# Other places for two kinds of transposes, another engine for the last roots, and smaller first loads in a decoder layer on eight cores

**Profile.** How to read it: one execution, slowest core, us unless ns; L and a number is a source line. 1 busy time by engine, 2 the same in 40 slices (tenths; PEclk the granted TensorE clock), 3 DMA queues, 4 the chain that set the end, 5 groups by cost and what they waited for, 6 DMA issues and landing times.

```text
span 1063.4 us, 17090 instructions; the slowest of 8 cores (1061.0 to 1063.4 us)
## 1 busy us (share of the span) xinstructions
PE 1016.2 (96%) x5910; PEld 496.8 (47%) x5910; DVE 588.9 (55%) x1230; ACT 373.3 (35%) x579; POOL 106.9 (10%) x161
## 2 busy tenths in 40 slices
PE   9999998899999999999999999888999999999996
PEld 3455454454444444444444645444444444444443
DVE  5785666654967311344576736766476842124354
ACT  0465655541324300331124656555213331013212
POOL 4120000000110000001222000000010100000024
PEclk9999999999999999999999999999999999999998
DMA  9987252231686720883157622422447176049011
GB/s 157 183 156 116 41 81 41 41 84 58 158 155 149 126 46 1 133 145 80 69 127 138 116 40 41 80 41 54 125 99 147 30 146 115 1 71 168 1 80 79
DMA packets 20629, 98.84 MB, mean 93 GB/s; under 512 B 2369, under 2 KB 3265, under 8 KB 12098
## 3 DMA queue, kind: packets, MB, share of 16 engines
q0 software_dynamic: 13200, 73.14, 40.6%
q1 hardware_dynamic: 7346, 24.61, 6.5%
HBM read 162.50 MB, written 8.39 MB: 161 GB/s over the span
## 4 chain that ended last, share of the span: by engine, by line
PE 86%; DVE 6%; issue 4%; ACT 2%; DVEq 0%; ACTq 0%
PE ps L299 58%; PE ps L626 20%; PE ps L340 3%; DVE scr L854 2%; ACT scr L1154 1%; PE ps L506 1%; PE ps L538 1%; DVE scr L866 1%; PE ps L493 1%; PE ps L375 1%; PE ps L584 1%; PE ps L306 0%; PE ps L528 0%; DVE den L880 0%; PE ps L527 0%
## 5 line engine op out<-in xcount | busy, mean ns | idle before, releaser
L299 PE MATMUL ps<-reg,ring 128*128 128x512 bf16 x1536 | 346.5, 380 | 4.3 <-DVE reg L923 2.5
L299 PE MATMUL ps<-xT_s,ring 128*128 128x512 bf16 x1104 | 256.0, 382 | 0.0
L299 PEld LDWEIGHTS ps<-reg,ring 128*128 128x128 bf16 x1536 | 147.5, 98 | 179.8 <-issue 9.4
L626 PE MATMUL ps<-ring,reg 128*128 128x512 bf16 x992 | 214.8, 379 | 0.0
L1221 ACT ACTIVATE scr<-ps 128x512 f32<-128x512 f32 x128 | 76.2, 597 | 262.6 <-PE ps L299 262.6
L299 PEld LDWEIGHTS ps<-xT_s,ring 128*128 128x128 bf16 x1104 | 104.2, 99 | 118.0 <-issue 8.5
L930 DVE SCALAR_TENSOR_TENSOR reg<-ps,scr 128x512 bf16<-128x512 f32 x128 | 88.3, 691 | 118.2 <-ACT scr L1221 117.8
L626 PEld LDWEIGHTS ps<-ring,reg 128*128 128x128 bf16 x992 | 97.1, 98 | 117.0
L1154 ACT ACTIVATE scr<-scr,amx 128x384 bf16<-128x384 f32 x128 | 71.5, 606 | 49.1 <-DVE amx L858 44.3
L1133 ACT ACTIVATE scr<-ps,hgate 128x512 f32<-128x512 f32 x64 | 43.9, 686 | 113.0 <-PE ps L299 112.8
L1296 POOL TENSOR_TENSOR lst<-lst,mhalf 128x1 f32<-128x1 f32 x48 | 48.1, 1002 | 352.1 <-DVE lst L679 161.8
(11 more groups left out here) (119 smaller groups left out, 898.2 us busy)
## 6 DMA issues: line engine op xcount, KB each, us to landing
ring<-wst POOLq DMA_DIRECT2D x62, 1024.0 KB, 10.9
regK<-x SPq DMA_DIRECT2D x16, 512.0 KB, 5.4
y<-scr SPq DMA_DIRECT2D x15, 512.0 KB, 2.7
lnbuf<-lnrep SPq DMA_DIRECT2D x4, 1024.0 KB, 10.3
xT_s<-xt POOLq DMA_DIRECT2D x2, 1024.0 KB, 20.3
ring<-wz POOLq DMA_DIRECT2D x2, 1024.0 KB, 8.2
ring<-wz POOLq DMA_DIRECT2D x7, 256.0 KB, 16.7
xT_s<-xt POOLq DMA_DIRECT2D x7, 256.0 KB, 15.5
```

The costliest lines, as they stand in the source:

```text
L299: r = eng.matmul(out, lhsT=lhs(k), rhs=rhs(k), start=(k == 0), stop=(k == 7))
L626: r = eng.matmul(ps[:, b + half, :], lhsT=hreg[fi // 8][:, th, fi % 8, bb * 128:bb * 128 + 128], rhs=w[:, fi % 4, half * 512:half * 512 + ...
```

**Timings so far.**

| what | value |
|---|---|
| time, median of 3 runs | 1064.87 us (1064.69 to 1064.92) |
| the profiled execution | 1064.98 us; its span on the slowest core 1063.4 us (all cores 1061.0 to 1063.4) |
| busy: PE, VectorE, ScalarE, GpSimd | 1016.2 (96%), 588.9 (55%), 373.3 (35%), 106.9 us (10%) |
| mean granted TensorE clock | 0.988 |
| chain that ended last | PE 86%, VectorE 6%, issue 4%, ScalarE 2% |
| attention of group 0 and group 1 (140 to 300, 640 to 800 us) | PE busy 148.02 and 146.46 of 160 us, granted clock 0.96 and 0.99 |
| 12 to 40 us | PE busy 28.00 of 28.00 us, DMA share 1.04 |
| tail | last matmul ends at 1053.24 us, last VectorE instruction at 1058.09, span 1063.4 |

**Computes.**

```python
def token_mixer(x, ...):
    h = x @ w_in + b_in
    q, k, v, z, gate_a, gate_g = jnp.split(h, offs, axis=-1)
    y_a = sliding_window_attention(q, k, v, sinks) @ w_br_a
    y_g = chunked_spatial_gating(jax.nn.gelu(z), g_ln_g, g_ln_b, g_w_s, g_b_s) @ w_br_g
    return (jax.nn.sigmoid(gate_a) * y_a + jax.nn.sigmoid(gate_g) * y_g) @ w_out

# attention, per head: p = exp(scores - m); probs = p / (sum(p) + exp(sink - m)); out = probs @ v
# gating: u * (tril(W_s) @ LN(v) + b) per chunk of 128 positions and group of 128 channels

def reference(x, ...):
    x = layer_norm(ALPHA * x + token_mixer(x, ...), ln1_g, ln1_b)
    x = layer_norm(ALPHA * x + jnp.square(jax.nn.relu(x @ w_up)) @ w_down, ln2_g, ln2_b)
    return x
```

**Change tried.**

- In attention, `attn_T` is issued on PE right behind `scores`, ahead of the step's first dense unit and of `probs_T`; ScalarE's copy of it moves to the start of its step.
- The first group's z starts on single k slices: the first pieces of x and of the weights are loaded and cast in halves (VectorE casts the first, ScalarE the second), 7 warming matmuls stand where 24 were, and the first u block comes in four pieces and is computed four banks at a time with K outermost.
- The causal mask of the spatial weights is applied behind the first group's v norms.
- The x1 transposes of blocks 4 to 7 come behind the 2nd, 4th, 6th and 7th of the remaining up units, instead of ahead of pairs of them.
- In the last group the roots of blocks 6 and 7 are ScalarE's Sqrt and a VectorE reciprocal instead of a GpSimd power; for block 6 VectorE adds half of the last bias.

```diff
+XT_AFTER = {1: 4, 3: 5, 5: 6, 6: 7}
@@ tensor
-            for _ in range(12):
+            for _ in range(2):
                 eng.matmul(ps[:, 5, :], lhsT=zero[:, 0:128], rhs=zero[:, 128:640], start=True, stop=True)
...
-            for i in range(12):
+            for i in range(5):
...
-                    for th, half, kp in [(0, 1, 0), (0, 0, 0), (0, 0, 1), (0, 1, 1), (1, 0, 0), (1, 1, 0), (1, 0, 1), (1, 1, 1),
-                                         (0, 0, 2), (0, 1, 2), (0, 0, 3), (0, 1, 3), (1, 0, 2), (1, 1, 2), (1, 0, 3), (1, 1, 3)]:
+                    for th, half, ks in ([(0, half, (k,)) for k in range(2) for half in range(2)] + [(0, half, (2, 3)) for half in range(2)]
+                                         + [(1, half, ks) for ks in ((0, 1), (2, 3)) for half in range(2)]
+                                         + [(th, half, ks) for th in range(2) for ks in ((4, 5), (6, 7)) for half in range(2)]):
...
+                    w = ring[2][:, :].rearrange("p (k n) -> p k n", k=8)
+                    for e0, ks in [(e0, range(k0, k0 + 4)) for k0 in (0, 4) for e0 in (0, 2)]:
+                        for kp in (ks[0] // 2, ks[0] // 2 + 1):
+                            pe.wait_ge(zu_in[kp], 16)
+                            for e, th in [(e0 + i, th) for i in range(2) for th in range(2)]:
...
                     if t < NU and t % 2 == 0:
                         scores(t)
+                    if t >= 5 and (t - 5) % 4 == 3:
+                        attn_T(t - 5)
                     for u in STEPS[t][0]:
                         dense(u, 6 + side)
                         side ^= 1
                     if 0 <= t - 2 < NU:
                         probs_T(t - 2)
-                    if t >= 5 and (t - 5) % 4 == 3:
-                        attn_T(t - 5)
...
-                for blk in range(4, 8):
-                    x1_T(blk)
-                    for _ in range(2):
-                        up(0, *ups.pop(0), of4())
-                for i, (fi, th) in enumerate(ups):
-                    up(0, fi, th, i % 8)
+                for i, u in enumerate(ups):
+                    up(0, *u, i % 8)
+                    if i in XT_AFTER:
+                        x1_T(XT_AFTER[i], (i + 4) % 8)
@@ vector, the last block
-            eng.tensor_scalar(out=t[:, 14:15], in0=t[:, 13:14], scalar1=EPS, scalar2=None, op0=ALU.add).then_inc(v_var, 1)
...
-            v.wait_ge(p_rstd, m + 1)
+            v.wait_ge(a_root, 2)
+            eng.reciprocal(out=t7[:, 15:16], in_=t7[:, 14:15]).then_inc(v_root, 1)
@@ scalar
-            a.wait_ge(wz_in[0][0], 16)
-            eng.activation(out=ring[0][:, 0:512], in_=stage[1][:, 0:512], func=AF.Copy).then_inc(a_w00, 1)
+            a.wait_ge(xs_in[1], 16)
+            eng.activation(out=xflat[0][:, 512:1024], in_=stage[0][:, 512:1024], func=AF.Copy).then_inc(a_c01, 1)
+            a.wait_ge(ws_in[1], 16)
+            eng.activation(out=ring[0][:, 512:1024], in_=stage[1][:, 512:1024], func=AF.Copy).then_inc(a_c01, 1)
...
+            eng.activation(out=t7[:, 14:15], in_=t7[:, 13:14], func=AF.Sqrt, bias=epsc[:, 0:1]).then_inc(a_root, 1)
@@ gpsimd
-            piece(ring[1], wz_d[1], 0, wz_in[1][0])
+            for k in range(2):
+                eng.dma_start(out=ring[1][:, k * 512:k * 512 + 512], in_=wz_d[1, 0][:, k * 512:k * 512 + 512]).then_inc(w1_in[k], 16)
...
+            for kp in range(4):
+                eng.dma_start(out=ring[2][:, kp * 1024:(kp + 1) * 1024], in_=wst_d[0][:, kp * 1024:(kp + 1) * 1024]).then_inc(zu_in[kp], 16)
@@ sync
-            ld(stage[0], xt_d[0, 0], x_in[0][0])
-            ld(stage[1], wz_d[0, 0], wz_in[0][0])
+            for k in range(2):
+                ld(stage[0][:, k * 512:k * 512 + 512], xt_d[0, 0][:, k * 512:k * 512 + 512], xs_in[k])
+                ld(stage[1][:, k * 512:k * 512 + 512], wz_d[0, 0][:, k * 512:k * 512 + 512], ws_in[k])
```

More of the change, by code:

```diff
@@ L225, in build_program @@
         x_in = [[sem("x_in%d%d" % (th, kp)) for kp in range(4)] for th in range(2)]
+        xs_in, ws_in, w1_in = [[sem("%s_in%d" % (n, k)) for k in range(2)] for n in ("xs", "ws", "w1")]
+        zu_in = [sem("zu_in%d" % kp) for kp in range(4)]
         xh_in = sem("xh_in")
@@ L397, in _ @@
                 if g == 0:
-                    for e in range(8):
+                    w = ring[2][:, :].rearrange("p (k n) -> p k n", k=8)
[3 more added lines that the diff above has]
+                            for e, th in [(e0 + i, th) for i in range(2) for th in range(2)]:
+                                b = 2 * e + th
+                                if kp == 0:
+                                    claim(("zu", g, e, th), b)
+                                for k in (2 * kp, 2 * kp + 1):
+                                    r = eng.matmul(ps[:, b, :], lhsT=w[:, k, e * 128:e * 128 + 128], rhs=xp[th][:, k, :], start=(k == 0), stop=(k == 7))
+                                if kp == 3:
+                                    r.then_inc(full[b], 1)
+                    for e in range(4, 8):
                         for th in range(2):
@@ L658, in _ @@
             eng.memset(mhalf[:], -0.5).then_inc(v_mhalf, 1)
+            eng.memset(epsc[:], EPS).then_inc(v_eps, 1)
+            v.wait_ge(xs_in[0], 16)
+            eng.tensor_copy(out=xflat[0][:, 0:512], in_=stage[0][:, 0:512]).then_inc(v_x00, 1)
+            v.wait_ge(ws_in[0], 16)
+            eng.tensor_copy(out=ring[0][:, 0:512], in_=stage[1][:, 0:512]).then_inc(v_w00, 1)
             for half in range(2):
@@ L722, in _ @@
                     zv_C(1)
+                    for blk in range(4, 8):
+                        zv_B(blk)
+                        zv_C(blk - 2)
+                    zv_C(6)
+                    zv_C(7)
                     v.wait_ge(wst_in, 16)
@@ L727, in _ @@
                     eng.memset(ones, 1.0).then_inc(v_ones, 1)
[L728 to L732, removed]
                     v.wait_ge(idf_in, 16)
@@ L950, in _ @@
                     out_A(blk)
[L951 to L954, removed]
+                for j in range(24):
                     up(0, i, *UPS0[i])
                     i += 1
[L957 to L960, removed]
+                    if j == 0:
+                        out_B(7)
+                    if j in XT_AFTER and XT_AFTER[j] in XT_ON_DVE:
+                        x1_T(XT_AFTER[j])
                 for blk in range(NB):
@@ L986, in _ @@
                     eng.tensor_scalar(out=t[:, 1:2], in0=t[:, 0:1], scalar1=-1.0 / D, scalar2=None, op0=ALU.mult).then_inc(v_negm, 1)
-                    v.wait_ge(a_ssq, g * 8 + blk + 1)
-                    eng.tensor_scalar(out=t[:, 14:15], in0=t[:, 2:3], scalar1=1.0 / D, scalar2=EPS, op0=ALU.mult, op1=ALU.add).then_inc(v_var, 1)
+                    if not (g == NG - 1 and blk == NB - 2):
+                        v.wait_ge(a_ssq, g * 8 + blk + 1)
+                        eng.tensor_scalar(out=t[:, 14:15], in0=t[:, 2:3], scalar1=1.0 / D, scalar2=EPS, op0=ALU.mult, op1=ALU.add).then_inc(v_var, 1)
                     v.wait_ge(v_negm, g * 8 + blk + 1)
@@ L998, in _ @@
                         eng.scalar_tensor_tensor(out=r2, in0=r2, scalar=t[:, 15:16], in1=lnbuf[:, 1, :], op0=ALU.mult, op1=ALU.add).then_inc(v_y, 1)
-            m = n0 + 23
-            t = lst[:, m % NST, :]
-            r2 = two(2 * (7 % 3))
+            t6, t7 = lst[:, (n0 + 22) % NST, :], lst[:, (n0 + 23) % NST, :]
+            r6, r7 = two(2 * (6 % 3)), two(2 * (7 % 3))
             xb_ = x1[:, 7, :]
+            halves = [slice(half * 512, half * 512 + 512) for half in range(2)]
+            v.wait_ge(a_root, 1)
+            eng.reciprocal(out=t6[:, 15:16], in_=t6[:, 14:15]).then_inc(v_root, 1)
             v.wait_ge(y_out[1], 16 * (3 + 2))
@@ L1009, in _ @@
                 v.wait_ge(*ready(u))
-                eng.tensor_tensor(out=r2[:, cs], in0=xb_[:, cs], in1=ps[:, bank(u), 0:n], op=ALU.add).then_inc(rd(u), 1)
+                eng.tensor_tensor(out=r7[:, cs], in0=xb_[:, cs], in1=ps[:, bank(u), 0:n], op=ALU.add).then_inc(rd(u), 1)
                 v.wait_ge(*taken(u))
                 for i, c1 in enumerate(range(c0, c0 + n, 256), i0):
-                    last = own(eng.bn_stats(out=fin[:, i * 6:i * 6 + 6], in_=r2[:, c1:c1 + min(n, 256)]))
+                    last = own(eng.bn_stats(out=fin[:, i * 6:i * 6 + 6], in_=r7[:, c1:c1 + min(n, 256)]))
@@ L1014, in _ @@
+                if ip == 0:
+                    v.wait_ge(a_y, 3)
+                    eng.tensor_tensor(out=r6[:, halves[1]], in0=r6[:, halves[1]], in1=lnbuf[:, 1, halves[1]], op=ALU.add).then_inc(v_y, 1)
             v.wait_ge(v_own.sem, last)
-            v.wait_ge(v_own.sem, own(eng.bn_aggr(out=t[:, 12:14], in_=fin[:])))
-            eng.tensor_scalar(out=t[:, 14:15], in0=t[:, 13:14], scalar1=EPS, scalar2=None, op0=ALU.add).then_inc(v_var, 1)
+            eng.bn_aggr(out=t7[:, 12:14], in_=fin[:]).then_inc(v_var, 1)
@@ L1017, in _ @@
+            v.wait_ge(v_var, n0 + 23)
             ns = []
```

(38 more changed lines are left out.)

73 lines of the change are left out of this document (42 added, 31 removed).

**Effect.** Run time stayed within half a per cent, down by 0.37%.

The changed kernel takes 1060.4 us (median of 13 runs) against 1064.92 us for the kernel before in the same session. The ratio, taken from the means of these runs (1060.9 and 1064.9 us), is 0.9963, with a 95% interval of 0.9953 to 0.9973: faster, by 3.9 us, where 8.9 us were forecast. The medians differ by 4.5 us, because the times of the changed kernel scatter more (1057.8 to 1063.5 us against 1064.7 to 1065.2). In a few runs of either kernel (up to 1210 us) the cores of a die were held back; they are left out of the ratio and of all that follows.

What follows compares the result with a forecast made beforehand. TensorE was taken as the bound, busy 96% of nearly all the span, so only its gaps, start and tail could be won. 1064.9 - 4 - 2 - 2.5 - 1 = 1055.4, taken as 1056 us, range 1048 to 1062.5.

Steps and rivals of the forecast that it cites:

- the new place of the attention-row transposes: In attention, transposes right behind the scores: the wait mostly changes its releaser, about 4 us gained over all.
- fewer falls of the clock: Granted clock of 0.96 between 140 and 300 us falls behind the longest attention gaps; slightly shorter ones may return 2 us.
- the start: PE's first useful matmul comes at 12.23 us; half-size pieces let some eight matmuls run earlier: about 2.5 us gained.
- the x1 transposes: Of PE's 2.5 + 1.7 us of gaps at the x1 transposes, perhaps 1 us goes.
- the tail: At the kernel's end GpSimd's root is traded for ScalarE's, with VectorE's own chain as long as before: 0 us.
- held back for the transfers at the start: 1056 taken instead of the summed 1055.4 us, since the start may lose some of its gain to the transfers.
- The first half of the argument: Moved attention-row transposes meet the previous unit's probabilities in the same bank and wait for ScalarE's copy, at 725.45 to 726.24.
- the sum of one step: One attention step with the new sequence ends at 729.3 against 729.75 us; even where the old wait was 1.6 us.
- The forecast's case for a slower kernel: Exponentials and gate evacuations some 1.6 us later each fourth unit stall PE, which starves early: 1067 us; slower 0.05.
- The failing step: At the start, some eight matmuls run before 10.71 us and the last piece still bounds the next ones.

**Why the time fell by 3.9 us and not by 8.9.**

The forecast was 1056 us from 1064.9: 4 us from the new place of the attention-row transposes, 2 us from fewer falls of the clock, 2.5 us at the start, 1 us from the x1 transposes and nothing at the tail, 9.5 us in all, of which 0.6 was held back for the transfers at the start. The direction was right; the gain was about half of the forecast (3.9 us by the means, 4.5 by the medians). Two terms had the wrong sign, three were too small or missing, and the clock's came nearest, two forecast against about three.

**The cause of the gain.** It is the x1 transposes of blocks 4 to 7 together with the queries' banks. Those two parts alone, put into the kernel before, made it 6.6 us faster (ratio 0.9938), more than the whole change does (0.9963). The x1 part was forecast at 1 us; it is 2.1 us in group 0 and 1.8 in group 1, worked out from the stretch behind attention (133.8 us before, 131.7 and 132.0 after). Of PE's 2.5 + 1.7 us of waits for x1 copies 0.9 us was left in that run and 0.6 in the changed kernel, with the banks turned over eight in place of four and the transposes spread among the up units. The waits stood in the rows; I took a quarter of them without a reason. The queries' term was left out of the sum: a line that neither the list of the change nor its diff shows gives the first eight queries the banks 0 to 7, and it takes away a wait of 1 us ahead of each group's first scores (2.0 us of PE's waits in all; group 1's stretch went from 253.4 to 252.3 us). A run of the change without these two parts was not made.

**The attention-row transposes: 4 us forecast, about 3 us lost on the mean core.** The first half of the argument held. In their new place they wait for ScalarE's copy of the previous unit's probabilities, since all these transposes share one bank, and 25.2 us of waits became 26.5 + 1.3 us. The step that failed is the sum of one step, carried over to all 16: it saved half a microsecond where the old wait was 2.3 us and was to come out even where that was 1.6. In group 1 of two executions that differ in the order alone, the waits of 2.27 us became 1.77 to 1.99, those of 1.6 us became 1.77, and the last two transposes of the group, behind the last scores, went from 0.81 and 0 to 2.21 and 0.65 us. So each group waits longer, 13.9 us against 12.4. With the same number of clock falls, attention and the stretch behind it took 1.0 to 1.7 us more per group with the new order, in the kernel before (with one fall 263.6 against 262.1 us) and in the changed one (261.3 against 259.7). With the new order alone in the kernel before, it took 1067.6 us, 2.6 us more. With the transposes put back into the changed kernel it took 1059.5 us, ratio 0.9936, no slower than the changed kernel. The forecast's case for a slower kernel, that exponentials delayed by the attention copy would stall PE, did not come: none of PE's waits of 0.6 us or more in all is for them.

**The clock: 2 us forecast, about 3 us won on the mean core.** Falls of TensorE's granted clock behind waits of 2.0 to 2.3 us cost 1.67 us each (eight matmuls in 3.56 us against 1.89). In attention and the stretch behind it the clock fell 4.8 times per core before and 2.9 times after, in one execution of each, so about 3.1 us came back, worked out as 1.9 falls of 1.65 us. The new order has a share in that, since with it alone the falls went from 4.8 to 3.0 per core; it gave back by the clock about what it cost in waits. But the forecast's reason, slightly shorter gaps, explains this only in part: the longest gaps went from 2.3 to 2.2 us, and the new start alone, which leaves them as they were, took the falls to 3.1. Why a wait of this length brings a fall on one core and not on another is not settled. The Trainium skill, "TensorE: Matmul & The Clock Gate", section "What's actually happening", calls the activity window free-running, so that the point at which the clock changes moves from run to run. The trace agrees as far as it goes: on cores that executed the same instructions in one execution of the changed kernel the clock fell 0 to 4 times.

**The start: 2.5 us forecast, 2.3 us lost in its own stretch.** The failing step was that the second slices would land when the whole first piece had. They landed later: the second weight slice was cast at 13.1 and 14.3 us on two cores, where the casts of the whole piece had begun at 10.7 and 10.8. On the first of them (core 2), the first half was issued at 1.9 us and landed 6.7 us later, the second was issued at 2.8 us and landed 10.2 us later; the whole piece was issued at 1.9 us and landed 8.8 us later, with the DMA share near 1.0 in both. The Trainium skill, "DMA: Bandwidth & Descriptors", section "Issuing engines are not separate DMA queues", says that loads issued by different engines run on the same 16 DMA engines and interleave. That agrees with this landing time, though no run here shows the order of the packets. Also, with 7 warming matmuls for 24, the first eight useful ones ran partly or wholly at the lower clock (2.2 to 3.6 us against 1.89), and PE then stood still for 0.9 to 3.4 us. z of group 0 so ended at 40.0 to 44.0 us instead of 38.7 to 40.0. With 24 warming matmuls and the rest of the new start it ended at 40.6 on average, 0.9 us earlier than with 7 in the same kernel, so that much of the loss is the clock. The kernel with all of the change but the new start took 1058.5 us (ratio 0.9933), 3.2 us better than the whole. Put into the kernel before alone, however, the new start made it 1.6 us faster, since attention with the stretch behind it took 2.9 and 1.3 us less, most of it fewer clock falls (3.1 per core against 4.8); why a start that ends 2 us later has fewer of them there is not settled.

**The tail: 0 forecast, 1.7 us won.** The distance from the last matmul to the end fell from 10.2 to 8.5 us (7.8 to 8.7 in all runs with the new tail, 10.2 to 10.5 in all without). The forecast looked at VectorE's chain, and that even got longer: its last instruction ended 4.9 us behind the last matmul before and 6.0 us after (core 4). What it passed over is that the program's end also waits for GpSimd. Each engine's list ends in a record called DRAIN. On core 4 of the kernel before (duration in ns, then the start in us):

```profile
L140 POOLq DRAIN  x1: 7692/7692/7692, 1053.1 to 1053.1; - x1
L140 SPq DRAIN  x1: 7/7/7, 1058.1 to 1058.1; - x1
```

and on core 4 of the changed kernel:

```profile
L141 POOLq DRAIN  x1: 8328/8328/8328, 1049.2 to 1049.2; - x1
L141 SPq DRAIN  x1: 7/7/7, 1058.6 to 1058.6; - x1
```

Before, GpSimd's last instruction was the root of block 7, 3.3 us behind the last matmul; its DRAIN lasted until 1060.8 us, 2.8 us after the last store had landed (1058.0), and the span ended at 1061.0. After, GpSimd is done 0.1 us behind the last matmul, its DRAIN ends at 1057.5 us, and the span ends at 1058.8, 0.3 us after the last store landed. It is so on all cores: the end follows GpSimd's DRAIN by 0.2 us in the five kernels with the old tail, and the landing of the last store by 0.3 us in the three with the new one. The list of waits calls the last wait of the old tail (2.9 us) one for TensorE's sequencer, but TensorE's own DRAIN had ended at 1050.8. So it is the roots after all, by way of GpSimd and not of VectorE; a run with the new tail alone was not made.

**The slowest of eight.** On the mean core the change is worth 7.1 us, close to the 8.9 of the sum, but that is luck: a loss of about 3 us stands where 4 were to be gained, a loss of 2.3 where 2.5 were, and x1, queries and tail made up for them. The forecast went on as if all cores moved together. They did before, within 2.4 us in the profiled execution, with four or five clock falls on each. Afterwards they stood 7.9 us apart, through the end of z (40.0 to 44.0 us) and the number of falls, none on one core and four on another, about 1.65 us each. The slowest core stands 4.3 us above the mean where it stood 1.1, and that takes 3.2 us. That is why the gains of the parts, each timed alone, do not add up in the metric. No single part is needed for this spread: the distance is 3.9 us with the attention order alone, 4.3 without the new start, 3.5 without the attention order, 1.8 with the new start alone and 1.4 with x1 and queries alone. What makes the number of falls differ is left open.

**What to carry to other kernels.**

When an operation is moved away from a wait for a shared buffer, ask what holds the buffer at the new place, and do the sum for every kind of step, the last ones too: a wait that changes its releaser is worth nothing, however long it is in the list. Where the clock falls a different number of times from core to core, compare stretches with equally many falls, or the two effects hide each other. Small waits behind a turn over too few banks are worth reading one by one; six of them, 4.2 us in the list, gave more than a reorder that touched 25.2 us. At the end of a program ask of each engine when it is done, also of one whose work nobody waits for. With eight cores timed by the slowest, forecast the spread of the cores as well as the mean, and time each part of a change by itself, since one of them can undo half of another.

**What the runs showed of the hardware.**

- Cores that execute the same instructions differ by whole falls of the clock, about 1.65 us apiece: attention with the stretch behind it read 259.6, 261.3 and 263.0 us in group 0 on cores 5, 6 and 4 of one execution of the changed kernel, with none, one and two falls.
- The falls in these stretches began within 1.4 us of the end of a wait of 2.0 to 2.3 us. In the kernel before 38 of 56 such waits had one, in the changed kernel 23 of 48; none of its 64 waits of 1.8 us had.
- The granted clock of a window is 1.00 over the first 12 us, though 12 matmuls of 512 columns took 5.28 us there, 0.44 us each, and 0.217 us each later (128 in 27.79 us). In the first microseconds the durations tell the level, not the clock's row.
- Halving a load did not halve its time to landing where the DMA engines were full: over the eight cores the first half (256 KB) of the weights landed 6.2 to 6.7 us after its issue and the second 10.0 to 11.5 us, one load of 512 KB 7.6 to 9.4 us.
- GpSimd's DRAIN at the program's end lasted until 6.7 us (with the old start) or 7.0 us (with the new one) behind the end of its last instruction, on every core of all eight kernels. Those of TensorE, VectorE and ScalarE took 0.3 to 1.2 us. Which work of GpSimd sets this time was not tried.
